# Row vectors spread by VectorE instead of matmuls, attention in 64-wide array tiles, small tables loaded by GpSimd

## The chip, the cores and the metric

The kernel runs on all 8 cores of one Trainium2 chip. Each core computes 64 of the 512 tokens, and no core talks to another. The metric is the device time of one execution, which is that of the slowest core. Before the change it is 221.62 us (median of 3 runs, 221.44 to 222.16).

## The reference

One layer of a decoder trunk on `x` of 512 tokens by 1024 channels, all in float32:

```
h = rms_norm(x, pre_mix_g);  q,k,v,u_pool,u_conv,g = split(h @ w_in)
A = attention(q,k,v, T5 bias) @ w_attn_o      # 8 heads of 64, causal; 512 keys are 2 blocks,
                                              # so all past keys are attended
B = pool_mixer(u_pool) @ w_pool_o             # trailing means of 2/4/8/16 minus token
C = conv_module(u_conv) @ w_conv_o            # GLU, depthwise conv of 31, LayerNorm, swish
merged = sum_i sigmoid(g_i + b_gate_i) * branch_i
x = x + rms_norm(merged @ w_out, post_mix_g)
gt, up = split(rms_norm(x, pre_ffn_g) @ w_ffn_in)
x = x + rms_norm((silu(gt) * up) @ w_ffn_out, post_ffn_g)
```

## The kernel before, in words

Every engine has its own instruction stream, written out by hand, and semaphores tie the streams together. There is no planner.

**SyncE (SP)** issues nearly all DMAs in one queue: 8 tiles of the transposed `x` and of `w_k` (256 KB each, lines 248 and 249), `w_v`, and then 61 chunks of weights of 1 MB or less (`STREAM`, line 274) into a ring of 15 slots. They come in the order q, conv, pool, gate_pool, gate_conv, gate_attn, branch, out, six parts of the feed-forward input (`ff0` to `ff2`, gate and up), down, down_end. A slot is filled again once TensorE has counted `chunk_used` up. In the same queue stand the store of the near bias (8 rows, line 265, ahead of chunk 1) and, ahead of chunk 11, two loads that read it back shifted by one element per query (line 271).

**TensorE (PE)** computes K (lines 702 to 714) and V (724 to 730) in split float32r for all 512 keys, with the row of 1/rms by way of `diag` in between (line 742, behind V's tile 3). From then on all is float32 on the core's own 64 tokens. A 64-row result uses half the array's columns, so each product is written as two halves side by side in the array (`halves`, 664). Order: q (256 columns), conv, q's transposes, the pad row, pool, the transposes of conv and pool, the scores, gate_pool, the transposes of the probabilities, the pool map, the mean of the conv branch, gate_conv, the conv variance, attention (851), the conv row, gate_attn, the three branches, out, the feed-forward part.

Row vectors that all partitions need (the mask of absent keys, `b_gate`, the gains of the two post-norms) lie in `rows` and are spread by matmuls of a ones row with the row (`row_halves`, 776, and line 804): ahead of each gate's product into the same bank, once for the pad mask into bank 7, and twice for the gains, which ScalarE copies out (454, 465).

The scores use a block-diagonal `q_bd` (two heads in one 128-row product, line 822). In attention each product of 128 by 128 computes two heads against two heads' probabilities, and only the two diagonal 64x64 blocks are kept (`attention`, 851, and 443).

**ScalarE (ACT)** issues the loads of `vec`, `tab`, `onehot` and `share` (355 to 358), rounds the weights, copies banks, computes exp and tanh. **GpSimd (POOL)** issues `pool_w` (306) and, when K and V are done, `rows` (322). It adds the squares, makes the sums of the pooling, the first half of the conv products (`conv_taps`, 238, 340) and the powers of -1/2. **VectorE (DVE)** makes the low parts, the softmax shift (569) and normalisation (577), the second half of the conv products (573) and their sums (581), and the mixing.

The T5 bias of near keys is a matmul of `tab` and `onehot` behind K's tile 0 (720). VectorE copies it to `near_sb` in its tile 2 (522), SyncE stores it, and VectorE waits for `near_stored` at line 533 before it writes `diag`, which lies on the same bytes.

## Time and profile before

| | |
|---|---|
| median of 3 runs | 221.62 us (221.44 to 222.16) |
| profiled execution | 219.48 us |
| its span, slowest core (3) | 217.6 us |
| spans of cores 0 to 7 | 217.1, 216.7, 217.4, 217.6, 217.3, 217.3, 216.1, 215.9 us |
| PE, PEld, DVE, ACT, POOL busy | 94%, 46%, 27%, 21%, 13% |
| moved by DMA | 68.15 MB, mean 313 GB/s |

The span runs from the first to the last instruction of a core; the 1.9 us between it and the execution's time lie around it. A busy PE is not PE at its peak, since the clock that it was granted varies. All times of rows are us from the span's start.

### The profile page before, as it was taken

Reading aid. Unit: us, or ns where it says so; the run is one execution under the profiler, and the core shown is the slowest. Engines: PE = TensorE matmul, PEld = TensorE weight load, DVE = VectorE, ACT = ScalarE, POOL = GpSimd, SP = SyncE. Lnnn points to the kernel's source line nnn. Section 1 sums busy time; section 2 is a strip of 40 time slices with the busy share of each in tenths; the row PEclk is TensorE's granted clock in tenths of the full one; section 3 lists DMA queues with packets and bytes.
Section 4 is the critical chain, followed back from the end, with each engine's and each line's share of the span. In section 5 each row is a group of like instructions: output and inputs, shape, how many; then the busy total and the mean of one; then the engine's idle time right before and its main releaser. Section 6 shows DMA issues by size and latency. Waiting matters only on the chain.

```text
span 217.6 us, 2170 instructions; the slowest of 8 cores (215.9 to 217.6 us)
## 1 busy us (share of the span) xinstructions
PE 205.1 (94%) x863; PEld 100.5 (46%) x863; DVE 58.8 (27%) x112; ACT 46.7 (21%) x93; POOL 28.1 (13%) x43
## 2 busy tenths in 40 slices
PE   7799999999999997599999998999999999999991
PEld 7578888678635434226533232233233244333320
DVE  0479642570003599500101410401011011100003
ACT  3679243210604511401301021201001011100001
POOL 7000793100300570001000000101000000000001
PEclk9999999999999999679888888678888888888886
DMA  5999999999899999999999999999999999999701
GB/s 133 277 314 349 352 337 349 340 328 319 280 320 355 328 343 324 342 349 346 351 331 346 348 339 339 333 336 334 355 346 314 332 356 339 345 339 340 252 17 48
DMA packets 12870, 68.15 MB, mean 313 GB/s; under 512 B 1747, under 2 KB 2748, under 8 KB 6076
## 3 DMA queue, kind: packets, MB, share of 16 engines
q1 hardware_dynamic: 12224, 67.78, 92.6%
q0 software_dynamic: 256, 0.09, 0.4%
q10 hardware_dynamic: 380, 0.14, 0.3%
q8 instruction: 7, 0.11, 0.2%
q14 instruction: 3, 0.02, 0.1%
HBM read 67.74 MB, written 0.27 MB: 312 GB/s over the span
## 4 chain that ended last, share of the span: by engine, by line
PE 55%; issue 30%; DVE 9%; DMA 2%; POOL 1%; ACT 1%; POOLq 0%; DVEq 0%; SPq 0%
PE bank L667 22%; PE bank L765 5%; PE bank L707 4%; PE bank L710 4%; PE bank L713 3%; PE bank L697 3%; PE bank L698 3%; PE bank L699 3%; DVE taps L243 3%; DMA kv_raw<-in_w_k_dram 2%; PE bank L856 2%; DVE y_conv L581 2%; PE bank L822 2%; PE bank L780 1%; DVE prob L577 1%
## 5 line engine op out<-in xcount | busy, mean ns | idle before, releaser
L667 PE MATMUL bank<-ring,xT 128*64 128x512 f32 (+1 forms) x192 | 48.2, 672 | 0.2 <-DVE xT L635 0.2
L667 PEld LDWEIGHTS bank<-ring,xT 128*64 128x64 f32 x192 | 16.2, 160 | 29.8 <-issue 29.8
L667 PE MATMUL bank<-ring,h_own 128*64 128x512 f32 (+1 forms) x128 | 27.8, 592 | 0.0
L667 PE MATMUL bank<-ring,ffT 128*64 128x512 f32 x88 | 23.6, 701 | 0.0
L667 PEld LDWEIGHTS bank<-ring,h_own 128*64 128x64 f32 x128 | 9.5, 147 | 18.8 <-issue 17.8
L508 DVE TENSOR_TENSOR kv_lo<-kv_raw,kv_hi 128x512 fp32r<-128x512 f32 x16 | 13.3, 837 | 17.0 <-ACT kv_hi L368 16.8
L667 PEld LDWEIGHTS bank<-ring,ffT 128*64 128x64 f32 x88 | 7.0, 156 | 14.8 <-issue 14.8
L368 ACT ACTIVATE kv_hi<-kv_raw 128x512 fp32r<-128x512 f32 x16 | 10.0, 628 | 15.9 <-PE bank L699 6.8
L697 PE MATMUL bank<-kv_hi,x_hi 128*128 128x512 f32 x32 | 13.1, 409 | 0.0
L699 PE MATMUL bank<-kv_hi,x_lo 128*128 128x512 f32 x32 | 12.5, 390 | 0.0
L698 PE MATMUL bank<-kv_lo,x_hi 128*128 128x512 f32 x32 | 12.5, 390 | 0.0
L707 PE MATMUL bank<-x_hi,kv_hi 128*128 128x512 f32 x32 | 9.7, 428 | 1.3 <-ACT kv_hi L368 1.3
L765 PE MATMUL bank<-ring,h_own 128*96 128x512 f32 (+1 forms) x32 | 10.8, 490 | 0.0
L710 PE MATMUL bank<-x_hi,kv_lo 128*128 128x512 f32 x32 | 9.2, 412 | 0.0
L314 POOL TENSOR_TENSOR ss<-ss,sq 128x512 f32<-128x512 f32 x6 | 9.1, 1512 | 0.5
L473 ACT ACTIVATE ff_tanh<-bank,stat 128x512 f32<-128x512 f32 (+1 forms) x3 | 2.0, 652 | 32.0 <-PE bank L667 20.8
L351 POOL TENSOR_TENSOR stat<-stat 128x1 f32<-128x1 f32 x1 | 0.6, 568 | 63.6 <-DVE stat L619 63.6
L667 PE MATMUL bank<-ring,mixT 128*64 128x512 f32 x32 | 8.6, 702 | 0.0
L713 PE MATMUL bank<-x_lo,kv_hi 128*128 128x512 f32 x32 | 8.6, 390 | 0.0
L707 PEld LDWEIGHTS bank<-x_hi,kv_hi 128*128 128x128 f32 x32 | 6.3, 204 | 3.2 <-issue 2.0
L765 PEld LDWEIGHTS bank<-ring,h_own 128*96 128x96 f32 x32 | 5.1, 163 | 5.6 <-issue 4.9
L425 ACT ACTIVATE gate<-bank 128x512 f32<-128x512 f32 x3 | 1.8, 598 | 26.4 <-PE bank L667 26.4
(158 smaller groups left out, 202.8 us busy)
## 6 DMA issues: line engine op xcount, KB each, us to landing
ring<-in_down_dram SPq DMA_DIRECT2D x10, 1024.0 KB, 21.7
ring<-in_ff_gate_dram SPq DMA_DIRECT2D x8, 1024.0 KB, 15.2
ring<-in_ff_up_dram SPq DMA_DIRECT2D x8, 1024.0 KB, 14.5
ring<-in_gate_pool_dram SPq DMA_DIRECT2D x4, 1024.0 KB, 31.6
ring<-in_gate_conv_dram SPq DMA_DIRECT2D x4, 1024.0 KB, 30.7
ring<-in_gate_attn_dram SPq DMA_DIRECT2D x4, 1024.0 KB, 22.0
ring<-in_branch_dram SPq DMA_DIRECT2D x4, 1024.0 KB, 21.1
ring<-in_out_dram SPq DMA_DIRECT2D x4, 1024.0 KB, 18.2
```

The source lines that it names most:

```text
L243: return engine.tensor_tensor(taps[c][:, :, :], windows, w, ALU.mult)
L314: pool.tensor_tensor(ss[:, :], ss[:, :], sq[:, k, :], ALU.add).then_inc(sq_added, 1)
L368: act.activation(kv_hi[:, i % KV_STAGE, :], kv_raw[:, i, :], ACT.Copy).then_inc(w_hi_made, 1)
L508: dve.tensor_tensor(kv_lo[:, i, :], kv_raw[:, i, :], kv_hi[:, i % KV_STAGE, :].bitcast(F32), ALU.subtract)\
L667: ins = pe.matmul(dst[64 * h:64 * h + 64, 0:n], lhsT, w[:, h * n:(h + 1) * n], start=start, stop=stop)
L697: pe.matmul(dst, a_hi, b_hi, start=start, stop=False)
L698: pe.matmul(dst, a_hi, b_lo, start=False, stop=False)
L699: return pe.matmul(dst, a_lo, b_hi, start=False, stop=stop)
L707: pe.matmul(bank[p][:, :], w_hi[p], x_hi[:, k, :], start=k == 0, stop=False)
L710: pe.matmul(bank[p][:, :], kv_lo[:, k, p * P:(p + 1) * P], x_hi[:, k, :], start=False, stop=False)
L713: ins = pe.matmul(bank[p][:, :], w_hi[p], x_lo[:, k, 0:SEQ], start=False, stop=k == KT - 1)
L765: ins = pe.matmul(dst[0:NEAR_TOK, 0:n], near[k], w[:, i, :], start=k == 0, stop=k == KT - 1)
```

## The change

Five edits. (1) The pad mask, the gate biases and the two gains get tiles of their own. Their four quadrant rows (partitions 0, 32, 64, 96) are loaded, and VectorE spreads each quadrant's first row with a stream shuffle. The gate biases are then added on VectorE, and ScalarE's tanh reads SBUF. (2) The scores run as 64x64 products, four to a pair of banks, and attention as 128x64 products, so `q_bd` and its zeroing go. The heads are placed in the order 0, 2, 1, 3, 4, 6, 5, 7. (3) On TensorE gate_conv moves ahead of the conv branch's mean, the mean and variance stand around the two parts of attention, and the conv row inside gate_attn. (4) `tab`, `onehot`, `share`, the pad rows and `pool_w` are issued by GpSimd once `x` tile 3 has landed. The near bias matmul moves from K's tile 0 to tile 4, VectorE's copy of it from tile 2 to 6, its store from chunk 1 to chunk 6. (5) `taps_0` no longer overlays `kT`, so GpSimd's conv products start at once when `u_conv` is there, ahead of the pooling sums.

```diff
-    rows = at("rows", A + 35, [3, 512])
-    q_bd = at("q_bd", A + 70, [PAIRS, P])
+    qT = at("qT", A + 70, [PAIRS, OWN])
+    pad_mask = at("pad_mask", A + 72, [SEQ])
...
-                if c == 1:
+                if c == 6:
                     sp.wait_ge(near_read, 1)
                     sp.dma_start(near_bias, near_sb[0:8, :]).then_inc(near_stored, 16)
...
+            link(pool.memset(pad_mask[:, :], 0.0))
+            pool.wait_ge(x_full[3], 16)
+            pool.dma_start(tab[0:BUCKETS, :], rel_bias).then_inc(table_full, 16)
+            pool.dma_start(onehot[0:BUCKETS + 1, :], onehot_in).then_inc(onehot_full, 16)
+            pool.dma_start(share[:, :, :], pool_share).then_inc(share_full, 16)
+            for r in range(4):
+                pool.dma_start(pad_mask[32 * r:32 * r + 1, :], pad_in[r:r + 1]).then_inc(pad_full, 16)
...
-            pool.memset(q_bd[:, :, :], 0.0).then_inc(q_bd_zeroed, 1)
...
             pool.wait_ge(kv_step, 2 * KT)
+            link(pool.memset(gate[:, :, :], 0.0))
             for r in range(4):
-                pool.dma_start(rows[32 * r:32 * r + 1, :, :], rows_in[r:r + 1]).then_inc(rows_full, 16)
+                pool.dma_start(gate[32 * r:32 * r + 1, :, :], gate_rows_in[r:r + 1]).then_inc(gate_rows_full, 16)
+            pool.wait_ge(conv_u_made, 1)
+            conv_taps(pool, 0).then_inc(taps_made, 1)
...
-            pool.wait_ge(conv_u_made, 1)
-            pool.wait_ge(score_full, PAIRS)
-            conv_taps(pool, 0).then_inc(taps_made, 1)
+            pool.wait_ge(taps_summed, 2)
+            for i, gain in enumerate((gain_mix, gain_ffn)):
+                link(pool.memset(gain[:, :], 0.0))
+                for r in range(4):
+                    pool.dma_start(gain[32 * r:32 * r + 1, :], gain_rows_in[r:r + 1, i]).then_inc(gain_rows_full, 16)
...
-                if k == 2:
+                if k == 6:
                     dve.wait_ge(near_made, 1)
...
+            def spread(t, full, n, made):
+                dve.wait_ge(full, n)
+                dve.stream_shuffle(t, t, [0] * 32).then_inc(made, 1)
+            spread(pad_mask[:, :], pad_full, 64, pad_spread)
+            for i in range(3):
+                spread(gate[:, i, :], gate_rows_full, 64, gate_spread)
             dve.wait_ge(q_turned, 1)
...
+            def gate_sum(name, i, b):
+                dve.wait_ge(chunk_used, AFTER[name])
+                dve.tensor_tensor(gate[:, i, :], bank[b][:, :], gate[:, i, :], ALU.add).then_inc(gate_summed, 1)
+            dve.wait_ge(gate_spread, 3)
+            gate_sum("gate_pool", 1, 1)
+            gate_sum("gate_conv", 2, 2)
             dve.wait_ge(mean_full, 1)
...
+            gate_sum("gate_attn", 0, 3)
+            for i, gain in enumerate((gain_mix, gain_ffn)):
+                spread(gain[:, :], gain_rows_full, 128, gain_spread)
             dve.wait_ge(y_tanh_made, 1)
...
-                if k == 0:
+                if k == 4:
                     pe.wait_ge(table_one, 1)
...
-            pe.matmul(bank[7][:, :], one, values, start=True, stop=True).then_inc(pad_full, 1)
...
-                pe.matmul(bank[4 + p][:, :], q_bd[:, p, :], kT[:, p, :], start=True, stop=True).then_inc(score_full, 1)
-            gate_unit("gate_pool", bank[1], R_GATE + 2)
+            for g in range(2):
+                for odd in range(2):
+                    r = slice(64 * odd, 64 * odd + 64)
+                    for half in range(2):
+                        p = 2 * g + half
+                        ins = pe.matmul(bank[4 + 2 * g + odd][64 * half:64 * half + 64, :], qT[r, QT_PLACE[p], :], kT[r, p, :],
+                                        start=True, stop=True)
+                    ins.then_inc(score_full, 1)
+            unit("gate_pool", bank[1], HALF, own)
...
+            pe.wait_ge(u_pool_made, 1)
+            unit("gate_conv", bank[2], HALF, own)
+            def attention(i):
+                pe.wait_ge(probT_made, 2 * i + 2)
+                for p in (2 * i, 2 * i + 1):
+                    for k in range(4):
+                        for odd in range(2):
+                            head = 2 * p + odd
+                            place = SCORE_HEADS.index(head)
+                            ins = pe.matmul(bank[ATTN_BANK[i]][64 * odd:64 * odd + 64, p * OWN:(p + 1) * OWN],
+                                            v_tok[:, k, head * HEAD:(head + 1) * HEAD],
+                                            probT[:, k, place // 2, 64 * (place % 2):64 * (place % 2) + 64],
+                                            start=k == 0, stop=k == 3)
+                ins.then_inc(attn_full, 1)
             pe.wait_ge(y_made, 2)
             pe.wait_ge(poolT_made, 2)
...
-            row_halves(bank[5], R_MIX, True).then_inc(gain_full, 1)
...
-            row_halves(bank[3], R_FFN, True).then_inc(gain_full, 1)
```

## Rows read from the trace of the kernel before

**Rows 1.** The page: granted TensorE clock and DMA share in 40 slices of the span.
```profile
PEclk9999999999999999679888888678888888888886
DMA  5999999999899999999999999999999999999701
```

**Rows 2.** Waits after 185 us, core 2, then core 6: total, times, longest.
```profile
PEld bank L667 <- DMA ring<-in_down_dram: 0.9, 1, 0.9
...
PEld bank L667 <- DMA ring<-in_down_dram: 1.5, 2, 1.1
```

**Rows 3.** Core 3: issue, landing and use of the last two chunks.
```profile
181.47 1.90 SPq L274 DMA_DIRECT2D ring<-in_down_end_dram  x2
...
DMA to landing us min/median/max: 26.4/26.5/26.5
...
210.63 0.17 PEld L667 LDWEIGHTS bank<-ring,ffT 128*64 128x64 f32 x2 [0.36 <-issue]
```

**Rows 4.** Stretches, core 3: length, PE, PEld, DVE, ACT, POOL busy, clock, DMA, GB/s.
```profile
85.00:88.50 3.50, 0.92 (x9) 0.78 (x7) 3.50 (x2) 1.74 (x4) 0.00 (x0) 0.96 0.98 328
88.50:92.40 3.90, 3.02 (x10) 1.31 (x12) 1.35 (x5) 0.73 (x3) 0.00 (x0) 0.50 1.01 345
165.00:190.00 25.00, 25.00 (x116) 9.31 (x114) 2.60 (x4) 2.46 (x4) 0.00 (x0) 0.81 1.00 339
```

**Rows 5.** Chain of waits, core 3: start, duration, what.
```profile
21.78 0.91 PE bank L713 x4
...
66.62 1.05 PE bank L804 x2
...
72.14 3.48 PE bank L822 x8
...
90.48 1.90 PE bank L780 x4
...
100.91 4.46 PE bank L856 x32
```

**Rows 6.** Order of time, core 3, 74 to 93 us.
```profile
75.54 1.07 PE L780 MATMUL bank<-rows,ones 1*64 1x512 f32 x4
76.06 4.08 POOL L243 TENSOR_TENSOR taps<-u_conv,vec 128x1984 f32<-128x1984 f32 x1
76.26 5.96 DVE L243 TENSOR_TENSOR taps<-u_conv,vec 128x1984 f32<-128x1984 f32 x1
...
89.38 1.10 PE L841 MATMUL bank<-y_conv,mean_w 128*128 128x64 f32 x4 [3.46 <-DVE y_conv L584]
```

**Rows 7.** The near bias store and what waits for it: order of time, then landings.
```profile
13.43 0.49 SPq L265 DMA_DIRECT2D near_bias<-near_sb  x1
...
41.54 0.87 DVE L535 TENSOR_SCALAR diag<-ident,stat 128x128 f32<-128x128 f32 x4 [1.16 <-POOL stat L319]
...
16.38 7.80 SPq L274 DMA_DIRECT2D ring<-in_gate_pool_dram  x4
...
ring<-in_gate_pool_dram SPq DMA_DIRECT2D x1, 1024.0 KB, 28.1
```

**Rows 8.** Groups by line: busy us, mean ns of one, idle time before.
```profile
L750 PE MATMUL bank<-ident,h_own 128*64 128x128 f32 x16 | 1.1, 279 | 0.0
L606 DVE SCALAR_TENSOR_TENSOR mix_a<-gate,bank 128x512 f32<-128x512 f32 x1 | 0.7, 689 | 10.2 <-PE bank L667 10.2
L306 POOL DMA_DIRECT2D pool_w<-in_w_pool_g_dram x4 | 2.4, 606 | 0.3 <-POOL pool_w L303 0.3
```

**Rows 9.** x tile 3's landing; GpSimd's queue: whole span, 60 to 66 us, landings.
```profile
13.22 0.72 ACT L376 ACTIVATE x_hi<-x_raw,vec 128x512 fp32r<-128x512 f32 x1 [1.25 <-DMA x_raw<-in_x_keys_dram]
...
q0 software_dynamic: 256, 0.09, 0.4%
...
q0 software_dynamic: 128, 0.02, 2.6%
...
rows<-in_rows_dram POOLq DMA_DIRECT2D x4, 6.0 KB, 7.1
```

More of the change, by code:

```diff
@@ L76 @@
     AFTER[_name] = _c + 1
+SCORE_HEADS = [0, 2, 1, 3, 4, 6, 5, 7]
+QT_PLACE = [0, 2, 1, 3]
 SLOTS = 15
@@ L436, in _, with gate_tanh @@
                                scale=vec[:, V_PSCALE + c:V_PSCALE + c + 1]).then_inc(poolT_made, 1)
-            gate_tanh("gate_conv", 2, 2)
+            def gate_tanh(n, i):
+                act.wait_ge(gate_summed, n)
+                act.activation(gate[:, i, :], gate[:, i, :], ACT.Tanh, scale=0.5).then_inc(gate_made, 1)
+            gate_tanh(1, 1)
+            gate_tanh(2, 2)
             for i, b in enumerate(ATTN_BANK):
                 act.wait_ge(attn_full, i + 1)
-                heads = bank[b][:, :].rearrange("p (a c) -> p a c", a=PAIRS)
-                for h in range(2):
-                    r = slice(64 * h, 64 * h + 64)
-                    act.activation(attnT[r, 2 * i:2 * i + 2, :], heads[r, 2 * i:2 * i + 2, r], ACT.Copy).then_inc(attnT_made, 1)
+                act.activation(attnT[:, 2 * i:2 * i + 2, :].rearrange("p a t -> p (a t)"), bank[b][:, 128 * i:128 * i + 128],
+                               ACT.Copy).then_inc(attnT_made, 1)
             act.wait_ge(y_normed, 1)
@@ L769, in near_unit @@
                 return ins
-            def row_of(row):
-                at_ = 32 * (row % 4)
-                return ones[at_:at_ + 1, 0:P], rows[at_:at_ + 1, row // 4, :]
-            def row_halves(dst, row, stop):
-                for h in range(2):
-                    one, values = row_of(row + h)
-                    ins = pe.matmul(dst[64 * h:64 * h + 64, :], one[:, 0:64], values, start=True, stop=stop)
-                return ins
-            def gate_unit(name, dst, row):
-                row_halves(dst, row, False)
-                c, k = FIRST[name], 0
-                while k < KT:
-                    w = chunk(c)
-                    for i in range(w.shape[1]):
-                        ins = halves(dst, HALF, own[k], w[:, i, :], False, k == KT - 1)
-                        k += 1
-                    ins.then_inc(chunk_used, 1)
-                    c += 1
             unit("q", bank[3], 256, own)
@@ L842, in _ @@
             ins.then_inc(mean_full, 1)
-            pe.wait_ge(u_pool_made, 1)
-            gate_unit("gate_conv", bank[2], R_GATE + 4)
+            pe.wait_ge(probT_made, PAIRS)
+            attention(0)
             pe.wait_ge(y_sq_made, 1)
@@ L849, in _ @@
             ins.then_inc(var_full, 1)
-            def attention(b, pairs):
-                for p in pairs:
-                    pe.wait_ge(probT_made, p + 1)
-                    for k in range(4):
-                        ins = pe.matmul(bank[b][:, p * P:(p + 1) * P], v_tok[:, k, p * P:(p + 1) * P], probT[:, k, p, :],
-                                        start=k == 0, stop=k == 3)
-                ins.then_inc(attn_full, 1)
-            pe.wait_ge(probT_made, PAIRS)
-            attention(ATTN_BANK[0], (0, 1))
-            attention(ATTN_BANK[1], (2, 3))
-            pe.wait_ge(conv_diag_made, 1)
-            pe.matmul(bank[0][:, 320:320 + OWN], ones[0:OWN, :], diag[0:OWN, 0, 0:OWN], start=True, stop=True)\
-                .then_inc(conv_row_full, 1)
-            pe.wait_ge(q_bd_made, 2)
-            gate_unit("gate_attn", bank[3], R_GATE)
+            attention(1)
+            c = FIRST["gate_attn"]
+            for k in range(KT):
+                if k % 2 == 0:
+                    w = chunk(c + k // 2)
+                if k == 4:
+                    pe.wait_ge(conv_diag_made, 1)
+                    pe.matmul(bank[0][:, 320:320 + OWN], ones[0:OWN, :], diag[0:OWN, 0, 0:OWN], start=True, stop=True)\
+                        .then_inc(conv_row_full, 1)
+                ins = halves(bank[3], HALF, own[k], w[:, k % 2, :], k == 0, k == KT - 1)
+                if k % 2:
+                    ins.then_inc(chunk_used, 1)
             b0 = FIRST["branch"]
@@ L1043, with quadrants @@
     x = a["x"][0]
[L1044 to L1045 removed]
+    def quadrants(v):
+        return np.repeat(v.reshape(-1, 2, HALF).transpose(1, 0, 2), 2, axis=0)
+    feeds["gate_rows"] = quadrants(a["b_gate"][0])
+    feeds["gain_rows"] = quadrants(np.concatenate([a["post_mix_g"][0], a["post_ffn_g"][0]]))
     in_maps = []
@@ L1050 @@
         keys = padded[::-1][:SEQ]
-        pad_row = np.where(np.arange(SEQ) < end, 0.0, MASKED).astype(np.float32)[None]
+        pad_row = np.where(np.arange(SEQ) < end, 0.0, MASKED).astype(np.float32)
         own = {
             "x_keys": keys.T.reshape(KT, P, SEQ),
-            "rows": np.concatenate([gains, pad_row, np.zeros_like(pad_row)], axis=0).reshape(3, 4, 512).transpose(1, 0, 2),
+            "pad": np.stack([pad_row] * 4),
             "share": pool_shares(core),
@@ L1062 @@
     out = nc.dram_tensor("out_0_dram", (P, HALF), F32, kind="ExternalOutput").ap()
-    build(nc, t["x_keys"], t["w_k"], t["w_v"], t, t["rows"], t["vecs"], t["share"], t["rel_bias"], t["onehot"],
+    build(nc, t["x_keys"], t["w_k"], t["w_v"], t, t["pad"], t["gate_rows"], t["gain_rows"], t["vecs"], t["share"], t["rel_bias"], t["onehot"],
           t["w_pool_g"], out)
```

68 lines of the change are left out of this document (22 added, 46 removed).

## The prediction

> **What bounds the kernel now.** I read the stretches first, for who is busy where, then the slices of the page, then the end of each core. TensorE looks like the bound: from 165 to 190 us it is busy 25.00 of 25.00 us [rows 4]. But the DMA share is 8 or 9 tenths in every slice from the second to the thirty-seventh [rows 1], and 0.98 to 1.01 in the stretches of [rows 4]. Both are full, so the question is which is done last. On core 3, the slowest, the last chunk is issued at about 183.05 us (the second of two that take 1.90 us from 181.47) and lands 26.5 us later, at 209.5; TensorE loads its first weights against it at 210.63 [rows 3]. So TensorE is only 1.1 us behind the queue, and had it been any amount faster, core 3 could have ended at best at 217.6 - 1.1 = 216.5 us. On core 2 TensorE already waits for a down chunk, 0.9 us, and core 6 waits twice, 1.5 us in all [rows 2]. Core 2 has a span of 217.4 us and no lead left to win. The kernel sits on two bounds less than 1.5 us apart, and the second is the weight stream.
>
> The clock matters for TensorE's side. It is full (1.00, 2.4 GHz) until about 88.5 us, 0.50 (1.2 GHz) from there past 92.4 us, full again for some 6 us, then 0.81, with another dip near 140 us [rows 1, 4].
>
> **The change part by part.** All is core 3's profiled execution.
>
> *Row matmuls.* The pad row goes: 1.05 us [rows 5]. The rows ahead of gate_pool: 1.07 us with its tail, 1.00 without [rows 6]. Those ahead of gate_conv: 1.90 us at half clock [rows 5], which is 0.95 at full; those ahead of gate_attn, the same work at 0.81, 1.2 us. The two gains stand where TensorE waits for VectorE's mixing anyway: nothing.
>
> *Scores.* Now 3.48 us for four products of 128x128 by 512 [rows 5]. Eight 64x64 products that fill the array four at a time take half, 1.74 us; if only two run beside each other they take 3.48. The rows of a gate stream two halves at once over different quadrants in 1.07 us for two products of 512 columns [rows 6], which is the nearest thing and says that they do run together. I take a gain of 1.74, bounds 0 and 1.74.
>
> *Order.* TensorE's wait of 3.46 us for `y_conv` goes [rows 6], because gate_conv stands in between. The mean's 1.10 us moves behind gate_conv.
>
> *Attention.* Now 32 instructions in 4.46 us at 0.81 [rows 5], 3.6 at full clock. After: 64 instructions of 64 columns, in pairs beside each other. Line 750 ran 16 such half-array instructions of 128 columns in 1.1 us, so 0.064 each without the tail [rows 8]: 64 of them are 4.1 at full clock, a loss of 0.6 us at 0.81. If the time goes with columns it is 2.05, a gain of 1.9. I take no change. The Trainium skill (TensorEngine Tiling, Performance Considerations, Instruction Overhead) says a matmul has an overhead of about 60 cycles and not to take a tiling factor from a dimension already small, which speaks for the dear end here; by it the sum below loses 0.6 us of TensorE's lead.
>
> *The store of the near bias.* This one costs. SyncE's queue is worked off in order. Before, the store was issued at 13.43 behind one ring chunk. Now it stands behind chunk 5, the first of gate_pool, which was issued at 16.38 and landed 28.1 us later, at 44.5 [rows 7]. VectorE waits for the store before `diag`, which it began at 41.54 [rows 7]; TensorE stands behind it with V's tile 3 done. So TensorE stalls about 3.0 us; bounds 1.5 (the store's few rows overtake slower parts of the chunk) and 6. Behind VectorE's wait lie two weight roundings and K's scaling, all needed later than 45 us. SyncE waits for it too, at chunk 11, but with five more chunks queued, 15 us of stream at the 3.05 us a MB that 339 GB/s of [rows 4] make with chunk size 1.05 MB, the queue doesn't run dry.
>
> *GpSimd's loads.* Eleven DMAs of 0.61 us [rows 8] from the landing of x tile 3, which ScalarE took up at 13.22 us [rows 9], are issued by 20 us, and the squares are wanted later. The table's two are out by 14.4 and land some 7.1 us after issue [rows 9], 21.5 us; TensorE ends K's tile 4 at 22.69 [rows 5], 22.2 without the near bias matmul ahead of it. Cost nothing, bounds 0 and 5 us. The Trainium skill (SBUF — State Buffer, the "DVE blocks DMA" trap) says that VectorE's two-port operations lock GpSimd out of writing descriptors; with its 3.1 us instead of 0.62 for one overlapped DMA, an estimate by that page, two DMAs are 5 us later and TensorE stalls some 4.5 us.
>
> *VectorE.* Four spreads ahead of `qT`, then three sums and two spreads. A shuffle isn't in this trace; line 606, a full pass of 512 columns, takes 0.69 [rows 8], which I take, with half and one and a half of it, 0.35 and 1.0, as bounds. The gate rows are issued after a zeroing, from 57.5 (60 with the store's 3 us), and land 7 us on [rows 9]; `qT` comes at about 70 to 71.5, TensorE's scores at 71 to 74: hidden, up to 1 us if not. The half of the conv products on VectorE took 5.96 us while GpSimd's took 4.08 beside it; from GpSimd's end at 80.14 to 82.22 is 2.08 us, all it needs alone [rows 6]. GpSimd now does its part while VectorE works on the scores from banks, so up to 3.5 us come off VectorE's chain, and the probabilities are ready about when TensorE, 4 us earlier, asks for them: 0 to 2 us of stall. `convT` now stands behind gate_attn's sum and the two gain spreads, 0.69 + 1.4 + 0.3 = 2.4 us against 2.1 us of the pool branch: 0.4 us lost.
>
> *Sum on TensorE.* Up to gate_conv: 1.05 + 1.74 + 1.00 + 3.46 + 1.90 + 1.10 (moved) - 3.0 - 1.0 (half of the possible stall) = 6.25 us, so gate_conv begins at 86.1 instead of 92.4. Until 92.4 there are 2.4 us at full clock and 3.9 at half, 4.35 of full work, which at 0.81 is 5.4 us at the end. Then +1.2 for the rows ahead of gate_attn, -0.6 for the mean, -0.4 for `convT`: a lead of 5.6 us, bounds about 0.5 (all the dear ends) and 9.
>
> *Sum on the queue.* All of that but 1.1 us is cut off by the stream on core 3. The ring's bytes are the same. Four row loads become 16, 12 more. Those four took 2.6% of 6 us, 0.16 us of all 16 engines or 0.04 each; by the whole span's row, 0.4% of 217.6 for eight, 0.11 each [rows 9]. Twelve more are 0.5 to 1.3 us; mine are shorter, so I take 0.3, with 0 as the low end since they may fill gaps. Core 3 then ends at 216.8. Core 2, with its landings unchanged, at 217.7. Which core gets a late last landing changes from run to run; I take 216.8 for the slowest.
>
> So the profiled execution goes from 219.48 to 218.7, and -0.8 us against the median of 221.62 gives **220.8 us**. The timed median lies 2.1 us above the profiled one; whether TensorE or the stream makes up that difference no row shows.
>
> **The rivals.**
>
> *The stream already binds (no change).* Core 2 is the rule: its last weights arrive as they are used, and with 0.3 us more of small loads and nothing else it goes from 217.4 to 217.7. Time 221.6, range 221.0 to 222.2. For it: [rows 2]. Against: five of the eight cores show no such wait.
>
> *TensorE's lead counts.* If the timed executions run with a worse granted clock than the profiled one, the difference of 2.1 us is TensorE's, and the stream lies that much further ahead: 1.1 + 2.1 - 0.3 = 2.9 us, 218.7. For it: the dips to 0.50 in [rows 1, 4], which another execution may have more of. If also the stream ended earlier, up to the whole lead of 5.6, 216.0.
>
> *The edits don't do what they say.* The 64x64 products don't run together and attention costs 0.6: the lead is 5.6 - 2.1 - 0.6 = 2.9 us, still over 1.1. The time would be the forecast's, so it has no case of its own.
>
> *Slower: the small loads on the queue.* At the dear price the 12 more transfers add 1.3 us to a stream that is the bound: 221.62 + 1.3 = 222.9. It decides once they cost more than TensorE's slack of 1.1 us on core 3; on core 2 from the first tenth. For it: 0.11 us a DMA in [rows 9]. Against: that row holds loads of 16 KB.
>
> *Slower: stalls ahead of 60 us eat the lead.* The store at its dear end (6 us) and the table's late landing (5 us) together take 8 us more than I count, over the lead of 5.6: 2.4 us slower, 224.0. It needs both.
>
> **How the numbers follow.** The forecast 0.43 (own range 219.9 to 221.3), the stream already binding 0.27, TensorE's lead 0.15, the small loads 0.11, the stalls 0.04. A measurement here tells 0.3%, 0.66 us, from no change. Faster by more: four fifths of the forecast, whose own range touches the bound, 0.34, the lead's 0.15, and a tenth of the second case, 0.03: 0.52. Slower by more: 0.15 less what of the small loads stays below 0.66, plus a little of the second case: 0.14. The rest 0.34. The range 218.5 to 222.4 leaves out the far ends.
>
> **What would show it.** Right: waits of TensorE on ring DMAs in the down part on most cores, each a few tenths to a few us; the last landing at 207 to 210 us as before; gate_conv starting near 86 us; no wait for `y_conv`. The store's step: TensorE idle near 42 to 45 us ahead of line 742's matmul. The scores' step: 1.7 or 3.5 us. GpSimd's: any wait for `onehot` near 22 us. Wrong: no waits on the ring and a span below 215 us, or a last landing more than 1 us later.

## The result: 0.4% slower, with TensorE well ahead and the weight queue late

Over 20 executions each the changed kernel takes 221.97 us in the median (220.99 to 223.92), the kernel before 222.01 (220.67 to 230.51). The ratio is 1.0038, with a 95% interval of 1.0019 to 1.0056: some 0.8 us slower, against a forecast of 0.8 us faster. Two later measurements gave 1.0048 (1.0019 to 1.0077) and 1.0044 (1.0018 to 1.0070). The medians are nearly equal and the ratio is not 1, because the ratio leaves disturbed executions out, of which the kernel before had more.

The profiled execution took 222.5 us, span 220.7 on core 3. Its page, to be laid beside [rows 1] (granted clock and DMA share in 40 slices; queues with packets, MB and share of the 16 engines):

```profile
PE 181.1 (82%) x881; PEld 89.7 (41%) x881; DVE 61.9 (28%) x126; ACT 45.3 (21%) x89; POOL 40.5 (18%) x61
...
PEclk9999999857999999999999969999999999999969
DMA  6999999999999999999999999999999999999601
...
q1 hardware_dynamic: 12224, 67.78, 92.3%
q0 software_dynamic: 736, 0.22, 0.8%
```

TensorE's share fell from 94% to 82% and the time did not fall. The weight queue (q1) is as full as before (92.6% then); GpSimd's queue (q0) carries 736 packets instead of the 256 of [rows 9]. The answer to [rows 2], TensorE's waits on core 2 (what was waited for: us in total, times, longest):

```profile
PE bank L688 <- DMA ring<-in_down_dram: 11.9, 10, 1.9
PE bank L688 <- DMA ring<-in_ff_up_dram: 7.9, 8, 1.4
PE bank L763 <- DVE diag L540: 5.1, 1, 5.1
PE bank L688 <- DMA ring<-in_ff_gate_dram: 2.3, 3, 1.3
```

Before, the matmuls of that core waited for no ring chunk at all and its weight loads (PEld, the row in [rows 2]) for 0.9 us; now the matmuls wait 22.1 us. The lead was won, and it is spent waiting. The chain of core 3 (start, duration, what), to be laid beside [rows 5]:

```profile
19.89 0.54 PE bank L741 x2
20.45 0.43 DVE near_sb L527
20.89 26.02 DMA near_bias<-near_sb
47.00 0.23 DVE diag L540
...
47.93 2.07 PE bank L763 x2
...
78.58 1.88 PE bank L819 x16
...
89.94 7.02 PE bank L688 x32
...
97.54 1.08 PE bank L849 x32
98.74 0.98 PE bank L849 x31
```

The near bias store takes 26.02 us to land and VectorE's `diag` stands behind it. The scores (line 819) take 1.88 us for 3.48, gate_conv begins at 89.94 for 92.4 in [rows 4], attention (line 849) takes 2.06 for 4.46. In order of time on core 3, the lines that answer [rows 6]:

```profile
79.20 4.11 POOL L244 TENSOR_TENSOR taps<-u_conv,vec 128x1984 f32<-128x1984 f32 x1 [12.05 <-DVE u_conv L573]
...
82.19 3.19 DVE L244 TENSOR_TENSOR taps<-u_conv,vec 128x1984 f32<-128x1984 f32 x1
83.26 2.49 POOL L338 TENSOR_TENSOR sum_a<-u_pool 128x190 f32<-128x190 f32 x1
...
96.89 0.66 PE L858 MATMUL bank<-y_conv,mean_w 128*128 128x64 f32 x4
```

The wait of 3.46 us for `y_conv` has gone, and VectorE's half of the taps takes 3.19 us for 5.96.

**Where the time is set.** The last packet of the last weight chunk lands at 208.3 us as a mean over the eight cores in the profile of before, and at 211.9 in that of after. That is 3.6 us, more than the 0.8 that the measurement gives, so the profile of before was not of an execution like the timed ones: it had taken 219.48 us, less than any of the 20 timed later. A comparison of two single profiles was not good enough here, and the experiments were laid out with this in view.

### The profile page after: what moved, and what is told of

Its sections match the earlier page's. It is cut to its first block, busy times and chain, and to the rows that moved or that the text cites. A ratio compares the mean times of both kernels' runs of the same rounds, so it can differ in the third digit from the quotient of the medians.

```text
span 220.7 us, 2234 instructions; the slowest of 8 cores (217.6 to 220.7 us)
## 1 busy us (share of the span) xinstructions
PE 181.1 (82%) x881; PEld 89.7 (41%) x881; DVE 61.9 (28%) x126; ACT 45.3 (21%) x89; POOL 40.5 (18%) x61
## 4 chain that ended last, share of the span: by engine, by line
PE 42%; issue 36%; DMA 14%; DVE 3%; ACT 1%; POOL 1%; SPq 1%; POOLq 0%; DVEq 0%
PE bank L688 21%; DMA near_bias<-near_sb 12%; PE bank L786 5%; DMA kv_raw<-in_w_k_dram 3%; PE bank L718 2%; PE bank L719 2%; PE bank L720 2%; PE bank L728 2%; PE bank L731 2%; PE bank L734 2%; PE bank L763 1%; PE bank L849 1%; PE bank L828 1%; PE bank L819 1%; PE bank L771 0%
## 5 line engine op out<-in xcount | busy, mean ns | idle before, releaser
L688 PE MATMUL bank<-ring,xT 128*64 128x512 f32 (+1 forms) x192 | 42.5, 582 | 10.2 <-DMA ring<-in_ff_up_dram 7.8
L688 PE MATMUL bank<-ring,ffT 128*64 128x512 f32 x88 | 22.6, 644 | 10.9 <-DMA ring<-in_down_dram 10.9
L688 PEld LDWEIGHTS bank<-ring,xT 128*64 128x64 f32 x192 | 13.2, 141 | 37.5 <-issue 19.3
L688 PE MATMUL bank<-ring,h_own 128*64 128x512 f32 (+1 forms) x128 | 25.2, 542 | 0.0
L513 DVE TENSOR_TENSOR kv_lo<-kv_raw,kv_hi 128x512 fp32r<-128x512 f32 x16 | 14.3, 902 | 12.7 <-ACT kv_hi L379 12.5
L688 PEld LDWEIGHTS bank<-ring,ffT 128*64 128x64 f32 x88 | 6.0, 143 | 26.2 <-DMA ring<-in_down_dram 14.0
L718 PE MATMUL bank<-kv_hi,x_hi 128*128 128x512 f32 x32 | 14.0, 439 | 0.0
L379 ACT ACTIVATE kv_hi<-kv_raw 128x512 fp32r<-128x512 f32 x16 | 10.1, 630 | 14.6 <-PE bank L720 6.8
L786 PE MATMUL bank<-ring,h_own 128*96 128x512 f32 (+1 forms) x32 | 10.7, 488 | 0.0
L670 DVE SCALAR_TENSOR_TENSOR ff<-ff_silu,stat,bank 128x512 f32<-128x512 f32 (+1 forms) x3 | 2.1, 703 | 23.4 <-PE bank L688 23.4
L484 ACT ACTIVATE ffT<-bank 128x512 f32<-128x512 f32 (+1 forms) x3 | 1.7, 562 | 33.6 <-PE bank L936 33.6
L763 PE MATMUL bank<-diag,ones 128*128 128x512 f32 x2 | 2.1, 1140 | 7.7 <-DVE diag L540 7.7
```

What stands on the lines that cost most here:

```text
L379: act.activation(kv_hi[:, i % KV_STAGE, :], kv_raw[:, i, :], ACT.Copy).then_inc(w_hi_made, 1)
L513: dve.tensor_tensor(kv_lo[:, i, :], kv_raw[:, i, :], kv_hi[:, i % KV_STAGE, :].bitcast(F32), ALU.subtract)\
L688: ins = pe.matmul(dst[64 * h:64 * h + 64, 0:n], lhsT, w[:, h * n:(h + 1) * n], start=start, stop=stop)
L718: pe.matmul(dst, a_hi, b_hi, start=start, stop=False)
L763: pe.matmul(bank[0][:, :], ones[:, :], diag[:, :, :].rearrange("p t c -> p (t c)"), start=True, stop=True)\
L786: ins = pe.matmul(dst[0:NEAR_TOK, 0:n], near[k], w[:, i, :], start=k == 0, stop=k == KT - 1)
```

## The experiments

The theories. **Stream**: the last landing sets the end, TensorE's work counts for nothing, and added or moved small transfers cost queue time. **TensorE**: the kernel ends with TensorE's work, and some stall or slower piece eats the gain. **Nothing**: the change makes no difference, and the profile of before was a lucky one.

### First group: parts of the change undone, work added

**e1**, the fourth part undone: tables by ScalarE at the start, near store ahead of chunk 1, its matmul behind tile 0.

```diff
-                if c == 6:
+                if c == 1:
-            pool.wait_ge(x_full[3], 16)
-            pool.dma_start(tab[0:BUCKETS, :], rel_bias).then_inc(table_full, 16)
+            act.dma_start(tab[0:BUCKETS, :], rel_bias).then_inc(table_full, 16)
...
```

> The kernel after, with its part 4 undone: tab, onehot and share issued by ScalarE at the start, pad rows and pool_w by GpSimd at once, the near bias matmul behind K's tile 0, VectorE's copy in tile 2, the store ahead of chunk 1. Theory A (the weight stream is the bound, and the table loads at 12 to 24 us push it back): the ring's bytes landed by 30 us come back to those of the kernel before (8.36 MB a core against 7.90), the last landing moves from 211.9 back by 1.4 us or so, and the time is 1 to 2 us below the kernel after, 0.3 to 0.8% below the kernel before. The TensorE stall ahead of the row matmul (7.7 us) goes, and that alone is worth nothing. Theory B (the stall at the store is what was lost): TensorE gains some 7 us and the time falls by 4 us or more. Theory C (where the table loads stand does not matter to the stream): bytes by 30 us stay near 7.9 MB and the time stays.

Measured 1.0041 (1.0018 to 1.0063). TensorE's wait for `diag` fell from 7.7 to 0.3 us on core 3, and that bought nothing. The queue did not come back to the 8.36 MB by 30 us either (8.05), and the last landing stayed late, at 212.5 us.

**e2**, only the store moved up, ahead of chunk 2 (`if c == 6` becomes `if c == 2`).

> The kernel after with one edit: the near bias store is issued ahead of chunk 2 instead of chunk 6, all else as after. It lands near 33 us and VectorE's wait for it and TensorE's 7.7 us stall go, while the loads of GpSimd stay where they are. Theory A (stream): time as the kernel after within 0.5 us, TensorE waits the 7 us later on the ring instead. Theory B (stall): 4 us or more faster than after.

Measured 1.0041 (1.0016 to 1.0066). Core 2's waits of TensorE:

```profile
PE bank L688 <- DMA ring<-in_down_dram: 11.5, 10, 1.9
PE bank L688 <- DMA ring<-in_ff_up_dram: 7.9, 8, 1.4
PE bank L688 <- DMA ring<-in_ff_gate_dram: 7.4, 7, 1.4
```

The wait for `diag` (5.1 us in the changed kernel) has gone from the list, and the waits on the ring are 4.7 us longer, 26.8 for 22.1, nearly all of it in ff_gate: 7.4 for 2.3. A stall taken away early comes back late.

**e3**, the 16 one-row loads merged into 4 loads of 4 rows.

```diff
-            for r in range(4):
-                pool.dma_start(gate[32 * r:32 * r + 1, :, :], gate_rows_in[r:r + 1]).then_inc(gate_rows_full, 16)
+            pool.dma_start(gate[0:P:32, :, :], gate_rows_in).then_inc(gate_rows_full, 16)
...
```

> The kernel after with the same rows loaded by fewer DMAs: each set of four quadrant rows in one DMA of four partitions, so GpSimd issues 4 row loads in all instead of 16 (bytes the same). Theory A1 (each GpSimd load costs the stream about 0.1 us whatever its size): 12 fewer give back some 1.2 us, of which 0.7 in 90 to 110 us (the step of 0.3 MB there goes), and the time is 1 us or so below after. Theory A2 (the bytes or packets cost): nothing changes, step of 0.3 MB and time as after.

Measured 1.0011 (0.9982 to 1.0040): the lowest of the group, but its interval holds the others' values, and f3 below does not repeat it.

**e4**, eight half-array products of gate_conv done once more ahead of it, some 3.5 us of TensorE's time.

> The kernel after with more work on TensorE: 8 half-array products of 512 columns more ahead of gate_conv (into the same bank, overwritten by gate_conv), 3.5 us at full clock. Theory A (stream): TensorE's waits on the ring are shorter by that much and the time is the kernel after's within 0.5 us. Theory B (TensorE still is the bound): 3.5 to 4.3 us slower.

Measured 1.0035 (1.0004 to 1.0066), as without them; the 3.5 to 4.3 us that the TensorE theory asked for would be 1.6 to 1.9%. That theory is out: work added and stalls removed both leave the time where it was.

### Second group: the kernel before with a cost added, and bytes left out

All on another chip, on which the kernel before takes 218.02 us.

**c1**, an untouched copy of the kernel before.

> The kernel before, unchanged, for a second profiled execution. Its first profiled execution took 219.48 us, less than any timed one (220.5 to 222.9 without the disturbed). Theory N (that execution had a fast stream by chance): the ring's bytes by 30 us are near 7.9 to 8.0 MB a core, not 8.36, the last landing is at 210 to 212 us, the span 219 to 220 us, and TensorE waits on the ring at the end on most cores. Theory A (the change itself pushes the stream back by 3.5 us): bytes 8.3 MB by 30 us, last landing 208.3, few waits, as in the first profile. Ratio to itself 1.000 within 0.002 either way.

It came out at 1.0031 (1.0008 to 1.0053). So a copy can measure 0.3% off, and a single 1.004 says little. The third and fourth groups have such a copy beside them; the first and the fifth have none. The theory of a lucky first profile expected a last landing at 210 to 212 us here and missed: c1's is at 207.7, with 8.37 MB landed by 30 us, as in the first profile of before (208.3, 8.36). The kernel before takes 218.02 us in the median on this chip and 219.36, 221.64, 221.72 and 222.38 on the four others, so a queue some 3 us ahead can belong to a chip and not only to an execution. Which chip the first profile was taken on isn't on record.

**c2** and **c3**, 16 loads of one row of 2 KB each in the kernel before, issued by GpSimd from 80 us and by ScalarE from 84 us:

```diff
+            for i in range(16):
+                pool.dma_start(gain_mix[8 * i:8 * i + 1, :], rows_in[0:1, 0]).then_inc(extra_full, 16)
...
+            act.wait_ge(extra_full, 256)
```

> The kernel before with 16 more row loads of 2 KB from GpSimd at about 81 to 90 us, into one-partition rows of a tile that is free then. Theory A1 (each load costs the stream about 0.06 to 0.11 us by its count): the stream loses 0.3 to 0.6 MB around 82 to 96 us and the time rises by 1.0 to 1.8 us (0.45 to 0.8%). Theory A2 (their bytes count, 32 KB): under 0.1 us, no change.

> The same 16 row loads, issued by ScalarE instead of GpSimd, at about 84 us. If the cost is GpSimd's queue: no change against the kernel before. If it is the count of small loads on the 16 engines whatever the queue: the same 1.0 to 1.8 us as with GpSimd's. TensorE's work behind ScalarE (the copies of the transposed probabilities) comes some us later, which on its own costs up to 2 us if TensorE is the bound and nothing if the stream is.

c2 gave 1.0086 (1.0055 to 1.0117), 0.55% or 1.2 us over c1, and c3 1.0164 (1.0125 to 1.0204), 2.9 us over it. The queue shows where: by 108 us c2's weight queue has brought 34.037 MB and c1's 34.389 (means of the cores), 0.35 MB less for 16 loads of 2 KB together 0.03 MB. At the queue's 0.34 MB a us that is 1.0 us, **0.065 us of the queue a load**. Nearly all of it is lost while the loads are in flight: c2 is level with c1 at 86 us and 0.30 MB behind at 98. c3 is different. At 98 us, with its loads issued and under way, it is only 0.10 MB behind c1, a third of c2's loss for the same bytes. The same bytes are not the same packets: c2 has 512 packets more than c1 in GpSimd's queue, 32 a load, and c3 has 32 more in ScalarE's (q10), 2 a load. The rest of c3's 2.9 us is another mechanism: the issues hold up ScalarE, TensorE waits 5.3 to 6.8 us for `poolT`, which ScalarE copies behind the probabilities, and the queue falls behind by 0.37 MB only by 108 us. So the price of 0.065 us is that of GpSimd's loads, and each of these figures is from one profiled execution.

**c4**, the changed kernel with half of each branch chunk not loaded, 2.1 MB less.

> The kernel after with the second half of each of the four branch chunks left out of the load, 2.1 MB less of 68; TensorE's work is unchanged and uses what stands in the slots. Theory A (stream is the bound to the end): 6 us less of stream, so 5 to 6.3 us faster than after, until TensorE binds; last landing near 206. Theory B (TensorE): no change.

0.9847 (0.9808 to 0.9886), 3.4 us less than before. Fewer bytes are the one edit that made the kernel faster. The 2.1 MB are 6.2 us of the queue, and not all of it came. On core 2, the slowest, TensorE is busy for 87.94 of the 92 us from 108 to 200 at a clock of 0.81, waits for no ring chunk, and ends 8.0 us after the last landing: there it is the bound. On cores 3 to 7 the end still comes 6.6 to 6.7 us after the landing, so there the queue is.

### Third group: controls and candidates together

**f1** and **f2**, the changed kernel and the kernel before, both untouched.

> The changed kernel unchanged, timed again with the kernel before and an untouched copy of that one (f2) on the same chip. Theory S (the weight queue binds; the added small loads put its last landing off from a mean of 208.3 us, seen in two profiles of the kernel before, to 211.9): the last landing is 3 to 4 us behind f2's and the kernel is 0.5 to 1.5% slower than f2. Theory N (no difference; the first profile of the kernel before was of a lucky execution): the ratio to f2 is within 0.3% of 1, and the last landings are within 1 us of each other. Theory T (TensorE bounds): faster than f2 by 1 us or more.

> Untouched copy of the kernel before, the control: its ratio to the kernel before is what this measurement gives for no change. It came out at 1.0031 (1.0008 to 1.0053) the last time. If the order of the runs has a bias, again 1.002 to 1.004; if that was scatter, 1.000. Bytes of the weight queue by 30 us: 8.36 MB, last landing at 207.7 to 208.3 us as in the other two profiles of it.

f1 1.0048 (1.0019 to 1.0077), f2 1.0004 (0.9983 to 1.0024); medians 222.48 and 221.59. This is the comparison to rely on: 0.4%, 0.9 us, with the last landing at 212.3 for 211.5. And f2 shows what the profile of before did not. TensorE's waits, core 2, then core 7:

```profile
PE bank L667 <- DMA ring<-in_down_dram: 10.3, 9, 1.6
PE bank L667 <- DMA ring<-in_ff_up_dram: 4.0, 4, 1.4
...
PE bank L667 <- DMA ring<-in_ff_gate_dram: 1.6, 2, 1.0
...
PE bank L667 <- DMA ring<-in_down_dram: 6.4, 9, 1.4
```

Set beside [rows 2], this is the same kernel: it already waits 15.9 us for the ring on core 2. Span and mean granted clock of these two cores:

```profile
core 2: 218.4 us, clock 0.974
...
core 7: 219.3 us, clock 0.896
```

So TensorE's 25.00 busy us of 25.00 in [rows 4] were the work at a granted clock of 0.81, which just kept up with the queue; at 1.00 the same work leaves gaps. g3 below, the same kernel on one more chip, has both in one execution: 14.4 to 15.2 us of such waits on cores 0, 1, 4 and 5, whose clock from 108 to 200 us is 0.98, and 1.2 us on cores 2 and 3 at 0.81. In f2, on either kind of core, the end is the landing and what follows it: 6.7 us on cores 0 to 5 and 7.5 on 6 and 7.

**f3**, e1 and e3 together, the best candidate.

> The changed kernel with its fourth part undone (the three tables by ScalarE at the start, the near store ahead of chunk 1, its matmul behind tile 0) and its 16 one-row loads merged into 4 loads of 4 rows. Theory S: of the 12 loads fewer, at 0.03 to 0.07 us each of the stream, 0.4 to 0.8 us come back: last landing at 211.2 to 211.6 us, 0.2 to 0.4% below f1. Theory N: equal to f1 and f2 within 0.3%. Theory T: below f1 by 1 us or more.

1.0040 (1.0022 to 1.0058): no better than f1. Four loads of four rows cost about what sixteen loads of one did (below), though GpSimd's queue carries 256 packets for them and all else, where f1's carries 736. So the number of packets alone does not make the price either.

**f4**, the changed kernel without its 16 row loads.

```diff
-            for r in range(4):
-                pool.dma_start(gate[32 * r:32 * r + 1, :, :], gate_rows_in[r:r + 1]).then_inc(gate_rows_full, 16)
+            pool.memset(gate[:, 0, 0:1], 0.0).then_inc(gate_rows_full, 1)
...
```

> The changed kernel without its 16 one-row loads: the mask, the gate rows and the gain rows stay zero, the shuffles and all that follows run as in the changed kernel. Theory S with all of the loss in these loads: the stream is at 30 us, 108 us and 204 us within 0.2 MB of f2's, and the kernel is 2 to 3 us below f1. Theory S2 (only the step at 90 to 108 us, some 350 KB, is theirs; the 460 KB lost between 18 and 30 us is of the order of the issues): last landing 1.0 us earlier than f1's, time 0.5 to 1.0 us below. Theory N: f1's time within 0.3%.

1.0039 (1.0012 to 1.0066), while its queue had come back to f2's within 0.06 MB from 60 us on. Time and queue disagreed, so it was run again (h1).

### Fourth group: both groups of transfers taken away

**g1**, e1 and f4 together; **g3** and **g4**, the kernels before and after untouched, on one chip.

> The changed kernel without its 16 one-row loads (mask, gate rows and gain rows stay zero, all work that follows runs) and with its fourth part undone: its transfers are those of the kernel before less the 4 loads of rows, its arithmetic is the changed kernel's. Theory D (the loss is in the transfers, a part in each of the two groups): the ratio to g3 is 0.998 to 1.001 and the last landing within 0.3 us of g3's. Theory C (the loss comes from something else, attention in tiles or the moved work of the engines): 1.003 to 1.005, as g4, with a last landing 0.7 us or more behind g3's.

> Untouched copy of the kernel before, the lower end of the scale on this chip: 1.000 to the kernel before, or up to 1.003 if what c1 showed repeats. Last landing at 211.5 us, as f2, where the chip is of that kind, or 207.7, as c1.

> Untouched changed kernel, the upper end of the scale: 1.003 to 1.005 to the kernel before, as at first and in f1, and a last landing 0.5 to 1.2 us behind g3's. If it comes within 0.1% of g3, the loss of 0.4% isn't one that can be relied on.

g1 1.0003 (0.9976 to 1.0030), g3 1.0017 (0.9995 to 1.0038), g4 1.0044 (1.0018 to 1.0070). With the transfers of before, less its four row loads, and the arithmetic of after the loss is gone, and nothing is gained either. Attention in tiles, fewer row matmuls and the rest of the reordering are worth nothing in time that a scale of some 0.3% can show.

**g2**, the fourth part alone, in the kernel before.

```diff
-                if c == 1:
+                if c == 6:
+            pool.wait_ge(x_full[3], 16)
+            pool.dma_start(tab[0:BUCKETS, :], rel_bias).then_inc(table_full, 16)
-            act.dma_start(tab[0:BUCKETS, :], rel_bias).then_inc(table_full, 16)
...
```

> The kernel before with the fourth part of the change alone: tables by GpSimd once the fourth x tile is there, near bias matmul behind tile 4, near store ahead of chunk 6. Theory D: it loses between 18 and 30 us against g3 (200 to 260 KB, 0.6 to 0.8 us of the queue, as f1 against f2), and the time is 0.2 to 0.4% above g3's. Theory C: g3's time within 0.15%.

1.0146 (1.0106 to 1.0185), 3 us slower, more than either theory had. The stretches 90 to 110 us and 108 to 200 us of core 2 (length, busy us of PE, PEld, DVE, ACT and POOL, clock, DMA share, GB/s):

```profile
90.00:110.00 20.00, 16.55 (x84) 8.19 (x83) 6.63 (x11) 3.67 (x9) 0.56 (x1) 0.83 0.87 275
108.00:200.00 92.00, 90.33 (x391) 32.93 (x393) 11.45 (x25) 9.84 (x23) 2.08 (x5) 0.85 0.99 331
```

Here the queue itself falls to 0.87 and 275 GB/s. The reading, which fits the rows but was not tested by itself, is that TensorE, 5.1 us late from the stall and with the wait of 3.4 us for `y_conv` still ahead of it, doesn't free ring slots in time: of the 20 us it is busy for 16.55. The queue is 1.4 MB behind g3's by 120 us and doesn't make it up. So the kernel before has less than 5 us of TensorE's lead to give, and the fourth part costs nothing in the changed kernel only because the other parts had won that lead.

### Fifth group: which transfers

**h1** is f4 once more, **h2** e1 once more, on one chip.

> The changed kernel without its 16 one-row loads (mask, gate rows and gain rows stay zero, all work that follows runs), tables moved as in the change; f4 once more. Theory R (the row loads cost 160 to 260 KB of the queue at 0.34 MB/us, 0.5 to 0.8 us; the moved tables nothing, since what they cost by 30 us is given back when the queue waits for slots before 60 us): 1.000 to 1.002 to the kernel before. Theory M (the moved tables and their stall cost it): 1.003 to 1.005.

> The changed kernel with its fourth part undone, row loads as in the change; e1 once more. Theory R: 1.003 to 1.005 to the kernel before, 0.2% or more above h1. Theory M: 1.000 to 1.002, 0.2% or more below h1. Both at 1.003 to 1.005 would say that either group alone is enough, or that neither is it.

h1 1.0003 (0.9975 to 1.0031), h2 1.0037 (1.0014 to 1.0059). By this pair it is the row loads and not the moved tables, but the two intervals overlap, and f4, the same kernel as h1, had given 1.0039. Time alone does not decide; the queue speaks for the row loads. MB that the weight queue has landed, mean of the eight cores, counted from its packets:

```
                               by 30   by 60  by 108  by 204   last landing
f2 before                      8.106  17.828  33.707  65.960   211.5
h1 after, no row loads         7.935  17.845  33.724  65.885   211.8
f4 the same, first time        7.925  17.832  33.656  65.924   212.0
f3 tables early, loads merged  8.107  17.807  33.511  65.757   212.2
h2 tables early                8.084  17.800  33.526  65.797   212.0
f1 after                       7.849  17.809  33.445  65.584   212.3
g3 before, other chip          8.291  17.992  34.194  66.665   209.5
g1 tables early, no row loads  8.291  18.008  34.202  66.761   208.8
g4 after                       8.146  18.015  34.009  66.504   210.1
```

The f rows are of one chip, the g rows of another, h1 and h2 of a third on which the kernel before has no profile. Two things happen. Kernels with the moved tables are 0.15 to 0.26 MB behind by 30 us, and level again by 60: from 54 to 60 us the DMA share of core 2 is 0.83 in g3, 0.89 in g4 and 0.96 in f1, so the queue isn't full there. In g3 SyncE, which issues the chunks, stands for up to 5.9 us in that stretch waiting for TensorE to free a slot. So what was lost earlier is made up. Between 60 and 108 us, where the gate rows (65 us) and the gain rows (93 and 96 us) are loaded, f1 loses 0.24 MB against f2, g4 0.21 against g3, h2 0.15 against h1 and f3 0.18 against f2, while h1, f4 and g1 lose 0.00 to 0.06 against f2, f2 and g3. This stays to the end. The stretch 60 to 108 us on core 0 (columns as above), first of f2:

```profile
60.00:108.00 48.00, 44.41 (x194) 20.61 (x194) 19.56 (x32) 12.39 (x31) 7.64 (x9) 0.89 0.99 335
```

Of f1:

```profile
60.00:108.00 48.00, 47.86 (x298) 23.57 (x299) 20.01 (x41) 15.28 (x36) 18.46 (x24) 1.00 1.00 330
```

Of h1:

```profile
60.00:108.00 48.00, 47.33 (x295) 21.99 (x296) 21.85 (x45) 15.61 (x36) 12.77 (x15) 1.00 1.00 334
```

The DMA share is full in all three; what differs is what comes through: 335, 330 and 334 GB/s. 5 GB/s for 48 us are 0.24 MB. The stretch 92 to 108 us of f1, queues (packets, MB, share of the 16 engines), shows GpSimd's:

```profile
q1 hardware_dynamic: 722, 5.26, 97.1%
q0 software_dynamic: 256, 0.02, 1.1%
```

The eight loads of 2 KB are 256 packets. They are seen for 1.1% of the engines, 0.18 of 16 us. In c2, 82 to 108 us, the sixteen have 1.3%, 0.34 us, and cost the queue 1.0 us. So the time in which packets are seen understates the price of such a load from GpSimd by three times.

**Time against landing.** Median less the mean last landing in the profile, in us: c1 11.1, c2 10.3, g1 10.6, g3 10.5, g4 10.1, f2 10.1, f1 10.2, f4 10.7, h1 10.5, h2 10.6, e1 10.1, e2 10.5, e3 9.8, e4 10.1. The landings lie between 207.7 and 212.5, and the remainder moves by 1.3 and not with them. Where TensorE is late it is longer: g2 11.6, c3 11.9.

## Why the prediction was wrong, step by step

**The queue's base: the step that failed.** "TensorE is only 1.1 us behind the queue" was right for that execution, and "All of that but 1.1 us is cut off" treated it as the usual one. The working had seen that the timed median lay 2.1 us above the profiled one and that no row showed whose difference it was. In f2, whose median of 221.59 us is that of the timed executions, it is the stream's: the last landing is at 211.5, not 208.3, and TensorE waits 14.8 to 17.0 us for the ring on cores 0 to 5 and 6.3 and 6.4 on cores 6 and 7. There was no gain to have, and g1 against g3 found none on a chip of 219.4 us either. The rival that the stream already binds, with 0.27, was the nearest case, with the small loads on top of it: core 2's [rows 2] and the DMA share of [rows 1] spoke for it, and "five of the eight cores show no such wait" said little, as in that execution all eight cores had a clock of 0.79 to 0.81 from 108 to 200 us.

**The price of the small loads: the right term, too small.** Taken at 0.3 us for 12, with 0.5 to 1.3 as the dear end. The queue lost 0.15 to 0.24 MB, 0.45 to 0.7 us, and c2 gives 0.065 us a load, 0.8 us for 12. The price had been worked out as 0.04 to 0.11 us each from the time in which packets are seen [rows 9], 0.5 to 1.3 us in all, and then cut to 0.3 because "mine are shorter". That cut is what failed: loads of 2 KB cost 0.065 us each, inside the band read from loads of 16 KB. The Trainium skill (Perfetto Trace Analysis, DMA Optimizations) says that DMAs under 2 KB have a significant overhead for each transfer and that batching small ones into larger ones helps. c2's loads, just at that size, agree with the first half with 0.065 us each. Merging here put four rows into one DMA but left them apart in four partitions, and f3 still lost 0.18 MB for f1's 0.24; rows made longer were not tried. Both steps together, no gain and 0.5 to 0.8 us of loss, give 222.1 to 222.4 from the median of 221.62, near the 221.97 and 222.48 of the two measurements.

**The sign of being wrong was named.** "a last landing more than 1 us later" was to be it, and the profile showed 211.9 for 208.3. Of that, f1 against f2 leaves 0.9 us to the change.

**The store: right mechanism, mis-sized.** 3.0 us were taken, bounds 1.5 and 6; TensorE waited 7.7 us on core 3, 5.1 on core 2, and 2.9 to 7.9 in g4. The store landed 26.0 us after its issue at 20.89, at 46.9, where the chunk ahead of it had been expected at 44.5. It cost nothing in the end (e2). What it did to the clock is below.

**Scores.** 1.74 taken, 3.48 - 1.88 = 1.60 measured: four at a time.

**Attention.** No change was taken, between a loss of 0.6 and a gain of 1.9. The 64 instructions took 2.06 us at full clock where the old took 3.6 of full work: a gain of 1.5, near the end that goes by columns. Each half-array instruction of 64 columns took 0.032 us, half of the 0.064 of 128 columns in [rows 8]. The Trainium skill (TensorEngine Tiling, Performance Considerations, Instruction Overhead) had spoken for the dear end; it puts the overhead at about 60 cycles, the latency of a free dimension of 60. At 64 columns here no such floor shows, and halving the columns from 128 halved the time.

**Order, mean, `y_conv`.** The wait of 3.46 us went, VectorE's chain became shorter by the 2.8 us of its taps, and the transposes of the probabilities began at 87.40 with no stall, where 1.0 us had been put into the sum. gate_conv began at 89.94 for the 86.1 forecast, 3.8 us late: the store's excess of 4.7, less the stall of 1.0 that didn't come.

**GpSimd's loads.** They cost TensorE nothing, as forecast. GpSimd's wait for `x` tile 3 ended at 10.86 us, where 13.2 had been taken, the tables were issued from then on, and the near bias matmul began without a wait:

```profile
10.86 0.79 POOL L308 DMA_DIRECT2D tab<-in_rel_bias_dram  x1 [7.09 <-DMA x_raw<-in_x_keys_dram]
11.65 0.56 POOL L309 DMA_DIRECT2D onehot<-in_onehot_dram  x1
...
19.82 0.60 PE L741 MATMUL bank<-onehot,tab 33*8 33x256 f32 x2
```

The prediction's estimate by the Trainium skill (SBUF — State Buffer, the "DVE blocks DMA" trap) had TensorE waiting some 4.5 us there, and it doesn't. The page speaks of VectorE's two-port modes, which an fp32 copy triggers. Beside the issues VectorE ran two-input instructions of 0.69 and 0.75 us and copies of 0.20 us, so this run doesn't try the rule on a long copy.

**Shuffles and sums.** 0.69 us were taken for each; groups by line (busy us, mean ns, idle before):

```profile
L600 DVE TENSOR_TENSOR gate<-bank,gate 128x512 f32<-128x512 f32 x3 | 2.1, 690 | 7.2 <-PE bank L688 7.2
L557 DVE STREAM_SHUFFLE gate<-gate 128x512 f32<-128x512 f32 x3 | 2.0, 732 | 0.0
```

**TensorE's lead.** 5.6 us were forecast. Measured by TensorE's waits on the ring, f1 has 2.3 to 7.8 us more than f2 on the same chip, 4.3 as a mean of the eight cores: about that size, and not in the time. Clocks differ between the two executions on some cores, and that is in these figures too.

**What stays open.** f4 measured 1.0039 and h1, the same kernel, 1.0003: the intervals overlap, and the scale of this measurement is no finer. By copies of before at 1.0004, 1.0017 and 1.0031 the loss is some 0.1 to 0.4%, each end with an uncertainty of about 0.3%, and that the row loads cause it rests on the queue's bytes more than on the times. Why the profile of before had a queue 3 us ahead of f2's isn't settled. c1 and g3, on chips where the kernel before takes 218.02 and 219.36 us, land at 207.7 and 209.5, so the chip may be all of it. The rate of that profile from 108 to 204 us was 0.339 MB a us, f2's 0.336, g3's 0.338 and c1's 0.340.

## What to carry to other kernels

Before a gain of a compute engine is counted, ask which of two full resources is waited for in a usual execution: if the profiled time lies under all the timed ones, its slack is not the kernel's, and a core whose clock is high shows it, since there the gaps open. Where a stream is full nearly from beginning to end, what it is charged counts first: here each small load from GpSimd cost it three times the time in which its packets are seen, and no saving of TensorE bought anything. Stalls are still worth counting, because the lead that hides them is finite: the same edit cost nothing in one kernel and 3 us in the other.

## What was not expected of the hardware

The clock. In the changed kernel TensorE stands idle for up to 8 us before 48 us and comes back at 0.50 for some 5 us; from 108 to 200 us the clock is then 0.98 on cores 2 to 7, where before it fell to 0.81 [rows 4]. The stall is not what keeps it up: f3, without one, has 0.98 to 1.00 on all eight cores. The stretch 140 to 190 us of the profiled execution, core 0, then core 2:

```profile
140.00:190.00 50.00, 47.67 (x200) 16.21 (x198) 4.21 (x7) 3.15 (x5) 0.96 (x3) 0.81 0.99 337
...
140.00:190.00 50.00, 35.27 (x170) 10.94 (x168) 3.35 (x5) 2.46 (x4) 0.00 (x0) 1.00 1.00 337
```

The same work takes 47.67 busy us at 0.81 and 35.27 at 1.00 (where a further 14 are waits on the ring), and both get 337 GB/s; their spans are 220.0 and 217.6, with the last landing at 212.2 and 210.9. Which level a core is given differs between executions of one kernel as well: in f2 six cores had 0.98 to 1.00 from 108 to 200 us and two 0.84.

VectorE's and GpSimd's `TENSOR_TENSOR` from memory didn't advance together. VectorE's taps, begun at 82.19, end at 85.38, 2.07 us after GpSimd's end at 83.31, and in [rows 6] it was 2.08. The two had overlapped for 1.1 us here and for 3.9 us there and the rest took the same, so all of VectorE's work lies behind GpSimd's end. GpSimd's `sum_a` of 190 columns, begun at 83.26 beside it, took 2.49 us and ends 0.37 after VectorE's; the next one of 186 columns took 0.56.
